# Causal attention inside a one-core decoder layer: keys on partitions, no transposes, products of values two steps behind the scores

### What does this kernel compute?

```python
def forgetting_attention(q, k, v, log_f):      # q, k, v: (1, 8, 2048, 64)
    c = jnp.cumsum(log_f, axis=-1)
    scale = A_HEAD_DIM ** -0.5
    for blk in range(S // Q_BLOCK):            # blocks of 128 queries
        q0, q1 = blk * Q_BLOCK, (blk + 1) * Q_BLOCK
        s = jnp.einsum('bhqd,bhkd->bhqk', q[:, :, q0:q1], k[:, :, :q1]) * scale
        s = s + c[:, :, q0:q1, None] - c[:, :, None, :q1]
        mask = (q0 + jnp.arange(Q_BLOCK))[:, None] >= jnp.arange(q1)[None, :]
        p = jax.nn.softmax(jnp.where(mask, s, -jnp.inf), axis=-1)
        outs.append(jnp.einsum('bhqk,bhkd->bhqd', p, v[:, :, :q1]))
```

### Which lines change?

Two stages are touched. The projection stores the low half of the values ahead of the high half. Attention is written anew, with all heads unrolled. Its scores have 128 keys on the partitions and up to 512 queries (a chunk) in the columns, so that the probabilities are the moving operand of the product with the values and no transpose is left. A step is a pair of key tiles of one chunk; a head has 20 steps, 4 of them with 256 queries instead of 512. Since the minimum of a query's row is now needed before the scores are made, a sweep 11 steps ahead makes approximate scores (high parts alone) with queries on the partitions, VectorE reduces them, and the minima go through DRAM into one row of the operand of the scores. The sums of the rows come from a column of ones beside the values, and go through DRAM to be broadcast. GpSimd subtracts for the low parts. Probabilities before the split have two buffers, their high and low parts four. Each output chunk is scaled and stored as it is done, with features on partitions.

The loads of a head and the building of masks and edge rows are left out here.

```diff
-                nc.scalar.copy(out_v[c % 2][:, :, :, 0, :], aux[c % 2][:, :].rearrange("p (n h d) -> p n h d", n=TPC, h=2)).then_inc(v_hi, 1)
+                nc.scalar.copy(out_v[c % 2][:, :, :, 1, :], aux[c % 2][:, :].rearrange("p (n h d) -> p n h d", n=TPC, h=2)).then_inc(v_hi, 1)
...
-                dve.tensor_tensor(out_v[c % 2][:, :, :, 1, :], aux[c % 2][:, :].rearrange("p (n h d) -> p n h d", n=TPC, h=2),
-                                  out_v[c % 2][:, :, :, 0, :], ALU.subtract).then_inc(v_lo, 1)
+                dve.tensor_tensor(out_v[c % 2][:, :, :, 0, :], aux[c % 2][:, :].rearrange("p (n h d) -> p n h d", n=TPC, h=2),
+                                  out_v[c % 2][:, :, :, 1, :], ALU.subtract).then_inc(v_lo, 1)
...
+    LEAD = 11
+    PER_HEAD = NCH * (NCH + 1)
+    STEPS = HEADS * PER_HEAD
+    PIECES = HEADS * 2 * PER_HEAD
+    CHUNKS = HEADS * NCH
+    ROW_M = 3 * HD // 2
+    KA = ROW_M + 1
+
+    def step_of(t):
+        h, k = divmod(t, PER_HEAD)
+        c = 0
+        while k >= 2 * (c + 1):
+            k -= 2 * (c + 1)
+            c += 1
+        return h, c, 2 * k
+
+    def first_step(h, c):
+        return h * PER_HEAD + c * (c + 1)
+
+    def last_step(n):
+        h, c = divmod(n, NCH)
+        return first_step(h, c) + 2 * c + 1
+
...
+    def sweep_end(n):
+        h, c = divmod(n, NCH)
+        return (2 * first_step(h, c) + 4 * c + 3) // 2 - LEAD
...
+        probs = [sb(f"probs{b}", [P, 2, CH]) for b in range(2)]
+        p_hi = [sb(f"p_hi{b}", [P, 2, CH], F32R) for b in range(4)]
+        p_lo = [sb(f"p_lo{b}", [P, 2, CH], F32R) for b in range(4)]
...
+        st_ps = [ctx.enter_context(nc.psum_tensor(f"at_st{b}", [P, 2, CH], F32)) for b in range(2)]
+        a_ps = [ctx.enter_context(nc.psum_tensor(f"at_a{b}", [P, CH], F32)) for b in range(2)]
...
         @block.gpsimd
...
+            for t in range(STEPS):
+                left = 2 * P if step_of(t)[2] == 4 * step_of(t)[1] + 2 else 0
+                pool.wait_ge(high, t + 1)
+                if t >= 4:
+                    pool.wait_ge(weighed, t - 3)
+                pool.tensor_tensor(p_lo[t % 4][:, :, left:CH], probs[t % 2][:, :, left:CH], p_hi[t % 4][:, :, left:CH],
+                                   ALU.subtract).then_inc(low, 1)
 
         @block.sync
...
+                    if t == sweep_end(n) + 1:
+                        sp.wait_ge(least_set, n + 1)
+                        with nc.allow_non_contiguous_dma("one number per query"):
+                            sp.dma_start(scratch["least"][n // NCH, cols].rearrange("(t p) -> p t", p=P),
+                                         least_r[:, n % 2, :].bitcast(F32)).then_inc(least_stored, 16)
+                    if t == sweep_end(n) + 2:
+                        sp.wait_ge(least_stored, 16 * (n + 1))
+                        if n >= 2:
+                            sp.wait_ge(scored, first_step(*divmod(n - 2, NCH)) + 1)
+                        sp.dma_start(q_a[n // NCH % 2][ROW_M:KA, cols].bitcast(F32), scratch["least"][n // NCH:n // NCH + 1, cols]).then_inc(least_loaded[n % 2], 16)
+                    if t == last_step(n) + 4:
+                        sp.wait_ge(o_copied, n + 1)
+                        sp.dma_start(scratch["row_sums"][n // NCH:n // NCH + 1, cols], o_sb[n % 2][HD:HD + 1, :]).then_inc(sum_stored, 16)
+                    if t == last_step(n) + 5:
+                        sp.wait_ge(sum_stored, 16 * (n + 1))
+                        if n >= 2:
+                            sp.wait_ge(y_done, n - 1)
+                        sp.dma_start(sums[n % 2][:, :], scratch["row_sums"][n // NCH, cols].partition_broadcast(HD)).then_inc(sum_loaded[n % 2], 16)
+                    if t == last_step(n) + 9:
+                        sp.wait_ge(y_done, n + 1)
+                        sp.dma_start(y_rows[(n // NCH) * HD:(n // NCH + 1) * HD, cols], y_sb[n % 2][:, :]).then_inc(y_stored[n % 2], 16)
...
         @block.tensor
...
+                if n >= 2:
+                    pe.wait_ge(reduced, n - 1)
                 width = min(CH, (i + 1) * P - j * CH)
+                diag = j == groups_of(i) - 1
+                m = nc.tensor.matmul(a_ps[n % 2][:, 0:width], q_a[b][0:HD + 2, i * P:(i + 1) * P], k_a[b][0:HD + 2, j * CH:j * CH + width],
+                                     start=True, stop=not diag)
+                if diag:
+                    m = nc.tensor.matmul(a_ps[n % 2][:, width - P:width], ident_r[:, :], mask[:, :], start=False, stop=True)
+                m.then_inc(swept, 1)
+
...
+            def score(t):
+                h, c, kt = step_of(t)
                 b = h % 2
+                if t == first_step(h, 0):
+                    pe.wait_ge(low_loaded[b], 64 * (h // 2 + 1))
+                if t == first_step(h, c):
+                    pe.wait_ge(least_loaded[c % 2], 16 * ((h * NCH + c) // 2 + 1))
+                if t >= 2:
+                    pe.wait_ge(exped, t - 1)
+                left = 2 * P if kt == 4 * c + 2 else 0
+                diag = kt >= 4 * c
+                for u in range(2):
+                    keys = slice((kt + u) * P, (kt + u + 1) * P)
+                    queries = slice(c * CH + left, (c + 1) * CH)
+                    nc.tensor.matmul(st_ps[t % 2][:, u, left:CH], k_a[b][0:KA, keys], q_a[b][0:KA, queries], start=True, stop=False)
+                    m = nc.tensor.matmul(st_ps[t % 2][:, u, left:CH], k_b[b][:, keys], q_b[b][:, queries], start=False, stop=not diag)
+                    if diag:
+                        reach = (u + 1) * P
+                        m = nc.tensor.matmul(st_ps[t % 2][:, u, left:left + reach], ident_r[:, :], wide[:, 2 * P - reach:2 * P], start=False, stop=True)
                 m.then_inc(scored, 1)
 
+            def weigh(t):
+                h, c, kt = step_of(t)
+                b, n = h % 2, h * NCH + c
+                if t == first_step(h, 0):
+                    pe.wait_ge(v_loaded[b], 64 * (h // 2 + 1))
+                if kt == 0 and n >= 2:
+                    pe.wait_ge(o_copied, n - 1)
+                pe.wait_ge(low, t + 1)
+                for u in range(2):
+                    k = kt + u
+                    left = max(0, k - 4 * c) * P
+                    final = k == 4 * c + 3
+                    v_lo, v_hi = v_one[b][:, k, 0:HD], v_one[b][:, k, HD:2 * HD + 1]
+                    hi, lo = p_hi[t % 4][:, u, left:CH], p_lo[t % 4][:, u, left:CH]
+                    nc.tensor.matmul(o_ps[n % 2][0:HD + 1, left:CH], v_hi, hi, start=(k == 0), stop=False)
+                    nc.tensor.matmul(o_ps[n % 2][0:HD, left:CH], v_lo, hi, start=False, stop=False)
+                    m = nc.tensor.matmul(o_ps[n % 2][0:HD + 1, left:CH], v_hi, lo, start=False, stop=final)
                 m.then_inc(weighed, 1)
 
+            pe.wait_ge(edges_set, 13)
+            for t in range(-LEAD, STEPS + 2):
+                if 0 <= t + 1 < STEPS:
+                    score(t + 1)
+                for n in (2 * (t + LEAD), 2 * (t + LEAD) + 1):
+                    if n < PIECES:
+                        sweep(n)
+                if t >= 2:
+                    weigh(t - 2)
 
         @block.scalar
         def _(act):
+            def exponent(t):
+                left = 2 * P if step_of(t)[2] == 4 * step_of(t)[1] + 2 else 0
+                act.wait_ge(scored, t + 1)
+                if t >= 2:
+                    act.wait_ge(low, t - 1)
+                nc.scalar.activation(probs[t % 2][:, :, left:CH], st_ps[t % 2][:, :, left:CH], ACT.Exp, scale=-1.0).then_inc(exped, 1)
+                act.wait_ge(exped, t + 1)
+                if t >= 4:
+                    act.wait_ge(weighed, t - 3)
+                nc.scalar.copy(p_hi[t % 4][:, :, left:CH], probs[t % 2][:, :, left:CH]).then_inc(high, 1)
+
+            def copy_out(n):
+                act.wait_ge(weighed, last_step(n) + 1)
+                if n >= 2:
+                    act.wait_ge(y_done, n - 1)
+                    act.wait_ge(sum_stored, 16 * (n - 1))
+                nc.scalar.copy(o_sb[n % 2][:, :], o_ps[n % 2][0:HD + 1, :]).then_inc(o_copied, 1)
+
+            for t in range(STEPS + 4):
+                if t < STEPS:
+                    exponent(t)
+                for n in range(CHUNKS):
+                    if t == last_step(n) + 4:
+                        copy_out(n)
 
...
         @block.vector
...
+                dve.wait_ge(swept, n + 1)
+                dve.tensor_reduce(least[:, chunk % 2, i % TPC, j:j + 1], a_ps[n % 2][:, 0:width], AX.X, ALU.min).then_inc(reduced, 1)
...
+                dve.tensor_reduce(least_r[:, n % 2, :], least[:, n % 2, :, 0:c + 1], AX.X, ALU.min).then_inc(least_set, 1)
...
+                    part = sums[n % 2][:, q * P:(q + 1) * P]
+                    dve.reciprocal(part, part).then_inc(inverted, 1)
...
+                dve.tensor_tensor(y_sb[n % 2][:, :], o_sb[n % 2][0:HD, :], sums[n % 2][:, :], ALU.mult).then_inc(y_done, 1)
...
```

(187 more changed lines are left out.)

171 lines of the change are left out of this document (45 added, 126 removed).

### What does the profiler show before the change?

How to read it: one execution, slowest core, us unless ns; L and a number is a source line. 1 busy time by engine, 2 the same in 40 slices (tenths; PEclk the granted TensorE clock), 3 DMA queues, 4 the chain that set the end, 5 groups by cost and what they waited for, 6 DMA issues and landing times. The chain is left out here.

```text
span 2942.9 us, 43720 instructions
## 1 busy us (share of the span) xinstructions
PE 2720.7 (92%) x13770; PEld 2282.9 (78%) x13770; DVE 1558.6 (53%) x2626; ACT 1034.3 (35%) x1602; POOL 632.3 (21%) x401
## 2 busy tenths in 40 slices
PE   7999998999999999799999999699979948999995
PEld 5877777888888888698888898588868846777774
DVE  6367754441000000486677767577534368888884
ACT  6222212121111111354445445200021107788884
POOL 2211111111211211000000000334233223444442
PEclk9999999999999999897888889899989968999998
DMA  5223321102222221422211220877554429888884
GB/s 183 84 94 104 103 74 45 57 29 75 75 71 68 78 68 64 113 64 53 58 40 35 58 57 32 256 213 200 153 199 149 150 94 374 291 282 269 291 278 90
DMA packets 229728, 373.09 MB, mean 127 GB/s; under 512 B 21296, under 2 KB 138032, under 8 KB 219376
## 3 DMA queue, kind: packets, MB, share of 16 engines
q1 hardware_dynamic: 216096, 330.01, 35.0%
q0 software_dynamic: 13536, 41.96, 5.6%
HBM read 310.96 MB, written 112.33 MB: 144 GB/s over the span
## 5 line engine op out<-in xcount | busy, mean ns | idle before, releaser
L358 PE MATMUL p_main<-hT_hi,p_w_hi 128*128 128x512 f32 x1504 | 607.7, 404 | 0.0
L358 PE MATMUL p_main<-hT_hi,p_w_lo 128*128 128x512 f32 x1504 | 587.1, 390 | 0.0
L358 PE MATMUL p_main<-hT_lo,p_w_hi 128*128 128x512 f32 x1504 | 586.7, 390 | 0.0
L358 PEld LDWEIGHTS p_main<-hT_lo,p_w_hi 128*128 128x128 f32 x1504 | 283.1, 188 | 67.1 <-issue 10.5
L358 PEld LDWEIGHTS p_main<-hT_hi,p_w_hi 128*128 128x128 f32 x1504 | 283.0, 188 | 66.9 <-issue 10.7
L358 PEld LDWEIGHTS p_main<-hT_hi,p_w_lo 128*128 128x128 f32 x1504 | 282.8, 188 | 59.7
L1083 PE MATMUL at_o<-at_v_both,at_turned_hi 128*128 (+1 forms) x1088 | 299.8, 306 | 7.0 <-DVE at_y L1211 7.0
L98 POOL TENSOR_TENSOR p_w_hi<-p_w_raw,ones_col 128x1024 fp32r<-128x1024 f32 x49 | 94.3, 1924 | 917.5 <-PE p_main L358 857.7
L1084 PE MATMUL at_o<-at_v_both,at_turned_lo 128*128 (+1 forms) x1088 | 289.2, 296 | 0.0
L1149 ACT CAST at_turned_hi<-at_t 128x512 fp32r<-128x512 f32 (+1 forms) x320 | 165.6, 520 | 297.3 <-PE at_t L1066 296.3
L888 DVE COPY p_gate_bias_now<-p_gate_bias 128x1 f32 (+1 forms) x24 | 3.6, 153 | 470.4 <-ACT p_arena L669 470.4
(11 more groups left out here) (283 smaller groups left out, 5288.6 us busy)
## 6 DMA issues: line engine op xcount, KB each, us to landing
ex_raw_in<-in_w_dram SPq DMA_DIRECT2D x92, 1024.0 KB
ex_raw_out<-in_w_dram SPq DMA_DIRECT2D x46, 1024.0 KB
p_w_raw<-in_w_in_dram SPq DMA_DIRECT2D x49, 512.0 KB, 4.5
branch_gates<-p_arena SPq DMA_DIRECT2D x96, 256.0 KB, 2.2
me_gate<-branch_gates SPq DMA_DIRECT2D x32, 768.0 KB, 7.3
me_w_raw<-in_w_branch_dram SPq DMA_DIRECT2D x16, 768.0 KB, 9.7
me_y_lo<-branch_out SPq DMA_DIRECT2D x12, 1024.0 KB, 10.8
p_arena<-in_x_dram SPq DMA_DIRECT2D x16, 512.0 KB, 3.6
```

Of the source, the lines that this page charges most:

```text
L358: m = nc.tensor.matmul(main[c][:, :], w[b][:, k, :], h[:, k, cols], start=(n == 0), stop=(n == 3 * KD - 1))
```

### What were the times without the change?

| What | us |
|---|---|
| median of 3 runs | 2980.35 |
| lowest and highest run | 2975.59, 2980.82 |
| the profiled execution's own time | 2944.67 |
| its span in the profile | 2942.9 |
| mean granted TensorE clock | 0.944 |
| TensorE busy | 2720.7 (92%) |
| VectorE busy | 1558.6 (53%) |
| ScalarE busy | 1034.3 (35%) |
| GpSimd busy | 632.3 (21%) |

### What was predicted before the run?

TensorE was taken to bound attention, GpSimd close behind: 60 us a head with a part at the lower clock, 480 us, plus 20 ahead and 10 behind, about 510, 130 less; kernel 2850 us, from 2790 to 2920.

### Faster or slower?

Change in run time: +0.51%.

| What | before | after |
|---|---|---|
| median, us | 2976.98 (20 runs) | 2960.33 (20 runs) |
| lowest and highest, us | 2928.3, 3005.25 | 2955.9, 2971.66 |
| the profiled execution's own time, us | 2944.67 | 2971.66 |
| its span, us | 2942.9 | 2969.9 |
| first matmul of attention to first matmul of the merge, us | 647.8 | 669.6 |

The ratio of the time after to the time before is 1.0051, with a 95% interval of 1.0027 to 1.0075: half a per cent slower. The ratio leaves out disturbed runs, of which before had many, and so it points the other way than the two medians. The forecast of 130 us less did not come about, though TensorE was busy 103 us less. The profiled executions are no typical ones: that of before took 32 us less than its median, that of after 11 us more. So a difference of two stretches can be some 10 us off, and the medians of the kernel stand beside it.

The account below looks back on a forecast made before the run.

Parts of the forecast that it names:

- TensorE bound attention before, and its work would shrink: Attention's middle heads: TensorE busy 73.43 of 77 us; afterwards 111,616 columns a head, 49 us, some 52 with short matmuls.
- The pace of the columns: TensorE's matmuls in attention: 0.441 ns a column, some 52 us a head, expected as 56 at the full clock.
- The loop over ScalarE and GpSimd: Attention's two probability buffers: exponential 1.15, cast 1.06, subtraction 2.58 and hand-overs, 2.65 us a step; GpSimd 46 us a head.
- The minima coming through DRAM just ahead of the fourth chunk: Row minima's trip before the scores in each head: with two close limits, named as reason to expect 56 us a head.
- the closeness of the two bounds: TensorE at some 52 us a head and GpSimd at 46 in attention, a reason for expecting 56 us.
- The sums' trip: Round trip of the row sums at the end of attention: adds 10 us behind.
- The ends of the stage: Attention's start and end: constants, loads and eleven sweep steps add 20 us ahead, the sums' round trip 10 behind.
- the 22 us of the tail: Transposes at the end of attention: most of 22 us, gone within the stage's 130 us saving.
- The strongest way to end slower: TensorE in attention idles between hand-overs, clock 0.65: stage 670 us, kernel 3010; chance of slower overall 0.05.

### Why was the prediction wrong?

**The main cause.** Forecast were 2850 us for the kernel, from 2790 to 2920, with 510 us for attention in place of 640; measured were 2960.33 and 669.6 us. The change moves the work as intended, but it sends the row minima through DRAM with a store that scatters 512 numbers of 4 bytes. That store takes 8.4 us, the scores of the next chunk wait for its return, and the broadcast of the row sums queues behind it in the same DMA queue. With nothing altered but the store, made from 16 rows of 128 bytes after VectorE had turned the minima, the stage fell from 669.6 to 558.8 us and the kernel from 2960.33 to 2857.26 us, 0.973 of the time before (0.965 to 0.982). These 110.8 us are most of the 160 by which the stage missed its 510. Of them 81 were waits of TensorE for the minima and for VectorE, and 29 that it was busy less for the same matmuls, at a granted clock of 0.89 instead of 0.83.

**TensorE bound attention before, and its work would shrink: right.** TensorE was busy 597.0 us of the stage's 647.8 before and 494.0 of 669.6 after.

**The pace of the columns, 56 us a head at the full clock: right where the trips are gone.** With both trips through DRAM taken out a head took 55.6 us, at a mean clock of 0.98 in the middle of the stage. In the changed kernel it took 76.4 us, as long as the 77 before.

**The loop over ScalarE and GpSimd, forecast at 2.65 us a step as a bound near TensorE's: not the limit.** The exponential took 1.03, the cast 1.05 and the subtraction 2.40 us, about as forecast; ScalarE waited 2.6 us in all for GpSimd in the changed kernel, and 11.1 us with the trips gone.

**"The minima coming through DRAM just ahead of the fourth chunk" as a part of what lifts 52 us to 56: this is the step that failed.** The place was right: of the 98.5 us that the scores waited for the minima, 65.3 fell on the fourth chunks of the eight heads, about 8 us each, 17.5 on third chunks and 15.9 on the start of the stage. The price was wrong: the trip shared 4 us a head with the closeness of the two bounds, with no row behind it. Measured, the store alone is 8.4 us; the chain from the last reduction to the next scores was 11.5 us in the stall that the trace shows, of which 7.91 had TensorE idle. The Trainium skill, in DMA: Bandwidth & Descriptors, Rules for kernel authors, says that a strided or non-contiguous last dimension "Lowers to one descriptor per element"; the packets here agree, 15,872 fewer under 512 bytes with the turned store.

**The sums' trip, priced at 10 us behind the last head: a term left out.** It also runs for every chunk, and VectorE, in order, stops its reductions of the sweep for it: it waited 85.5 us, and TensorE's sweep waited 50.5 us for VectorE. What makes this trip long is what lies ahead of it in the one DMA queue. Of the 85.5 us, 46.9 fell in six heads where the broadcast had been issued right behind the loads of the next head and took 9.3 to 11.0 us, 15.1 behind a store of minima, and 19.6 at the end of the stage, where nothing lay ahead of it. With the minima's trip out, taking out the sums' trip too took the stage from 521.8 to 486.8 us, 35 us more. A larger lead shows how the trips hang together: with the sweep 15 steps ahead the scores' wait fell to 4.4 us, yet the sweep's wait for VectorE doubled to 98.8, and the kernel gained only 54 us, to 2906.55.

**The ends of the stage, forecast at 20 us ahead and 10 behind: too small.** The first scores came at 1243.4 us, 33 us after 1210.6 where attention had begun before: masks and edge rows delay the loads so that the sweep begins at 1216.8, and the first minima's trip follows. At the end, 25.3 us lie between the last product with the values (1861.07) and the merge, where 30.5 lay before (from 1827.9). So of the 22 us of the tail, most of which were to go, some 5 went: in the place of the transposes stand the sums' trip and 3.38 us of reciprocals.

**The strongest way to end slower, TensorE idle between hand-overs at a clock of 0.65 and a stage of 670 us: the number came true, by luck.** TensorE did idle, but in waits for DMAs, and its clock did not fall to 0.65; it was 0.83 over the stage, against 0.87 before.

**What stays open.** The turned store still left 72 us between its stage and that without trips. Taking out the rest of the minima's trip was worth up to 37 of them (up to 13 of these may come from the altered probabilities, and the scores waited 21.0 us for the minima with the turned store), and the sums' trip 35. Whether the clock's rise from 0.86 to 0.98 in the middle of the stage is a consequence of the shorter idle times alone was not tested apart. Neither another order of VectorE's work nor the next head's loads out of the way of the sums was tried.

### What carries over to other kernels?

When a change adds a round trip through DRAM ahead of work that can't start without it, cost it as a chain for every chunk (reduction, store, return, load) and hold it against the time between the last reduction and the first use. Look at the shape of the store before its size: 2 KB in 512 pieces cost 8.4 us, in 128 pieces 1.8, and a 0.21 us turn on VectorE was enough to make rows of 128 bytes. If no engine is full any more and a head takes as long as before, look at the DMA rows of the waits, and at what lies ahead of each small transfer in its queue.

### What did the runs show of the hardware?

- A store of 2 KB from 128 partitions landed 8.4 us after its issue in 512 pieces of 4 bytes, and in 1.8 us in 128 pieces of 16 bytes.
- Of the broadcasts of 512 sums to 64 partitions, those issued while such a store was under way in the same queue landed in 7.4 to 10.3 us. With the store turned, or without it, the median of all was 3.1 us. Right behind the four loads of a head they took 9.3 to 11.0 us, with the store or without it.
- Turning 128x32 numbers in blocks of 32x32 took VectorE 0.21 us:

```profile
L1210 DVE STREAM_TRANSPOSE at_least_t<-at_least_r x32: 210/211/214, 1221.0 to 1721.6; 128x32 f32<-128x32 f32 x32
```

- With the same matmuls, TensorE's granted clock between 1300 and 1640 us was 0.86 with the scattered store, 0.93 with the turned one and 0.98 without trips. In the first it was busy 266 us of 340, in the last 325.
